# Transposing the normed activations by DMA on the SP queue instead of by TensorE and ScalarE

## The chip, the cores and the metric

The kernel is written instruction by instruction for the engines of a Trainium2 chip and runs as the same program on all 8 of its cores, each with its own share of the batch and its own copy of the weights' traffic. No data passes between the cores. The metric is the device time in microseconds of the slowest core, the median over several executions. A profile and a trace of one execution on its slowest core (core 6) are at hand; all times below that are not medians come from that one.

## The reference

A decoder trunk of 4 layers works on a prompt of 8 x 2048 tokens and a sample group of 128 x 8 tokens, 1024 channels wide. A core has one prompt sequence and 128 sample tokens: 17 tiles of 128 tokens. A layer is:

```
h = rmsnorm(x, g_pre_mix)
z = h @ w_in                      (1024 -> 4608: a 512 | u 1024 | v 1024 | gate_a 1024 | gate_b 1024)
A = per_group_linear(trailing_mean(a) - a) * pool_scale @ w_branch_a
B = (gelu(u) * (tril(W_s) layernorm(gelu(v)) + b_s)) @ w_branch_b
x = x + rmsnorm((sigmoid(gate_a) * A + sigmoid(gate_b) * B) @ w_out, g_post_mix)
x = x + rmsnorm(relu(rmsnorm(x, g_pre_ffn) @ w_up)^2 @ w_down, g_post_ffn)
```

Outputs are the two x of the last layer and three small states (pooling rows and normalised v rows).

## The kernel before

**Phases.** The 17 tiles form three blocks: 0 and 1 of six tiles, 2 of five (four of the prompt, one of samples). For each layer the program runs the mixer of blocks 0, 1, 2 (`mix_phase`, L587) and then the channel mixer of blocks 0, 1, 2 (`ffn_phase`, L969). These are called mix0, mix1, mix2, ffn0, ffn1, ffn2 here. Nearly all products go through `proj_group` (L322, the matmul in L329): 8 matmuls of 128 x 128 by 384 or 512 columns into one of 6 rotating PSUM banks.

**Weights.** They arrive as 360 slabs of 128 x 4096 bf16, converted from float32 by the DMA, each issued from POOL (`pump`, L291, the DMA in L296) as soon as one of four slots (`wslot`) has been released by the last product that read it.

**x and h.** x lives in DRAM (yp, ys) between phases. The result of a phase is left in `oT`, six tiles of 128 tokens x 1024, float32, tokens on partitions. `boundary_steps` (L439) then makes for each tile: the square sum (L341, ScalarE), `post1` (L425, VectorE: scale and gain), the load of the old x into one of five `xin` buffers (`xload`, L434), `post2` (L428: the addition in L430 on VectorE, then the store of x, an SP DMA), `make_h` (L379: gain and scale on VectorE into one of two bf16 buffers `htok`, in L383 with the scale, in L387 without) and `trans_h` (L389).

**trans_h.** The products need h with channels on partitions, in `hT` (128 x 8 x 2176, bf16). `trans_h` has TensorE transpose the eight 128 x 128 blocks of a tile against an identity (L396) into one of two auxiliary PSUM banks, and ScalarE copies the bank into `hT` (L400). There are 136 such calls: 17 tiles at the start and, per layer, 17 after the mixer and (in all but the last) 17 after the channel mixer.

**Order.** Each engine runs its own instructions in program order, and the program is written out by Python. `Sched.op` (L58) puts the waits that the data need ahead of each instruction (the wait itself is in L83). A DMA of `Sched.dma` (L98) goes to the SP queue, takes the next of ten semaphores and first waits for the DMA that had that semaphore before. The boundary work of one block is no phase of its own: `Steps.flush` appends it to a background queue (`bgq`), and `tick` (L264), called once per product group, emits so many of its steps that they are spread over the phase (`set_pace`: 80 groups in the mixer, 58 in the channel mixer); `drain_bg` emits what is left. So the boundary of mix(b) is emitted during the next phase, and so is that of ffn(b). The tiles' `make_h` follow each other every second step after a mixer (`boundary_steps` kind 0) and every step after a channel mixer (kind 1), with `trans_h` of a tile emitted together with `make_h` of the next (`h_steps`, L402). `make_h` of tile i+2 writes the buffer that `trans_h` of tile i reads.

During ffn2 of layers 0 to 2 the queue holds first the boundary of ffn1 (its six `trans_h` are the last steps) and behind it `prep_steps(l + 1)` (L496): four SP loads (w_sp, b_sp, ln_b, w_pg), VectorE casts (L511, L512), and products on TensorE (L526, L540, L555) with a VectorE operation behind each, all for the next layer's spatial gating.

**Start.** The six tiles of block 0 are loaded, squared, scaled, turned into h and transposed one after the other (L1072 to L1079) before the first product; mix0 of layer 0 reads them at once, tiles 0 to 2 with its first four groups, tiles 3 to 5 with the next four. The other 11 tiles go through `init_steps` (L413) in the background of mix0 of layer 0. Small loads for constants and for `prep_steps(0)` stand behind the six tiles in the program.

Of the kernel before, what the change touches and what calls it, by code (L numbers as in the profile page):

```python
# [8 lines left out]
BF16 = mybir.dt.bfloat16  # L9
I32 = mybir.dt.int32  # L10
AF = mybir.ActivationFunctionType
# [17 lines left out]
NRING = 10  # L29
# [5 lines left out]
class Sched:  # L35
# [62 lines left out]
    def dma(self, reads, writes, out, in_):  # L98
        i = self.ring
        self.ring = (self.ring + 1) % NRING  # L100
        key = ("d", i)
        prev = (key, self.val[key])
        return self.op("sp", reads, writes, lambda e: e.dma_start(out=out, in_=in_), semkey=key, inc=16,
                       extra=(prev,) if prev[1] > 0 else ())

    def finish(self):
# [6 lines left out]
def build():  # L113
# [37 lines left out]
    with es:  # L151
        S = Sched(nc, es)

        def sb(name, shape, dt):
            return es.enter_context(nc.sbuf_tensor(name, shape, dt))

        hT = sb("hT", [128, 8, NTOK], BF16)
# [3 lines left out]
        htok = [sb(f"htok{i}", [128, 1024], BF16) for i in range(2)]  # L161
# [24 lines left out]
        ident16 = sb("ident16", [128, 128], BF16)  # L186
# [19 lines left out]
        ps = [es.enter_context(nc.psum_tensor(f"ps{i}", [128, 512], F32)) for i in range(8)]  # L206
# [3 lines left out]
        def nxt(name, n):  # L210
            v = st[name]
            st[name] = (v + 1) % n
            return v
# [4 lines left out]
        def aux():  # L218
            return AUX_BANKS[nxt("aux", len(AUX_BANKS))]
# [167 lines left out]
                     lambda e: e.tensor_tensor(out=htok[qh][:, :], in0=oT[:, i, :], in1=grow[1][:], op=ALU.mult))  # L387

        def trans_h(tile, qh):  # L389
            b = aux()  # L390
            pv = ps[b][:, :].bitcast(BF16).rearrange("p (c t) -> p c t", c=8)

            def emit(e):
                last = None
                for c in range(8):
                    last = e.transpose(out=pv[:, c, :], in_=htok[qh][:, c * 128:(c + 1) * 128], identity=ident16[:])  # L396
                return last
            S.op("pe", [("htok", qh), "ident16"], [("ps", b)], emit)
            S.op("act", [("ps", b)], [("hT", tile)],
                 lambda e: e.activation(out=hT[:, :, tile * 128:(tile + 1) * 128], in_=pv, func=AF.Copy))  # L400

        def h_steps(P, at, tiles, norm, pitch):  # L402
            for i, tile in enumerate(tiles):
                q = {}

                def mk(i=i, q=q):
                    q["q"] = nxt("htok", 2)
                    make_h(i, norm, q["q"])
                P.add(at + pitch * i, mk)
                P.add(at + pitch * i + pitch, lambda tile=tile, q=q: trans_h(tile, q["q"]))  # L410
            return at + pitch * (len(tiles) - 1) + 3
# [660 lines left out]
        for i in range(6):  # L1072
            square_acc(i, ssq[:, i:i + 1], ("ssq", i))
            S.op("act", [("ssq", i)], ["rr"], lambda e, i=i: e.activation(out=rr[:, i:i + 1], in_=ssq[:, i:i + 1], func=AF.Ln,
                                                                         bias=EPS, scale=1.0 / 1024.0))
            S.op("act", ["rr"], ["rr"], lambda e, i=i: e.activation(out=rr[:, i:i + 1], in_=rr[:, i:i + 1], func=AF.Exp, scale=-0.5))
            q = nxt("htok", 2)
            make_h(i, True, q)
            trans_h(i, q)  # L1079
# [95 lines left out]
```

How the kernel before makes its waits and increments, by code:

```python
    def op(self, eng, reads, writes, emit, semkey=None, inc=1, extra=()):  # L58
        e = self.eng[eng]
        own = semkey if semkey is not None else eng
        deps = {}
        def add(d):
            if d is None:
                return
            k, v = d
            if k == eng and (eng == "pe" or not SAME_ENGINE_SYNC):
                return
            if deps.get(k, 0) < v:
                deps[k] = v
        for r in reads:
            add(self.lw.get(r))
        for w in writes:
            add(self.lw.get(w))
            for k, v in self.rd.get(w, {}).items():
                add((k, v))
        for d in extra:
            add(d)
        for k, v in deps.items():
            if self.seen[eng].get(k, 0) >= v:
                continue
            e.wait_ge(self.sems[k], v)
            self.seen[eng][k] = v
        inst = emit(e)
        self.val[own] += inc
        inst.then_inc(self.sems[own], inc)
        tick = (own, self.val[own])
        for w in writes:
            self.lw[w] = tick
            self.rd[w] = {}
        for r in reads:
            d = self.rd.setdefault(r, {})
            if d.get(own, 0) < tick[1]:
                d[own] = tick[1]
        return tick
# [9 lines left out]
    def finish(self):  # L106
        e = self.eng["sp"]
        for i in range(NRING):
            key = ("d", i)
            if self.val[key] > 0:
                e.wait_ge(self.sems[key], self.val[key])
```

## Time and profile before

| | |
|---|---|
| median of 3 runs | 3907.8 us (3907.71 to 4585.24) |
| profiled execution: span of the slowest core | 3903.9 us |
| spans of the 8 cores in it | 3884.3 to 3903.9 us |
| TensorE busy | 95%, granted clock 0.986 |
| VectorE, ScalarE, GpSimd busy | 42%, 36%, 8% |
| DMA: packets of the POOL queue, of the SP queue | 67.6%, 15.6% of the 16 DMA engines' time |

The profile puts each engine's busy time against the span, follows the chain of work that ended last back from the end, and groups instructions by source line; "PE" is TensorE's matmul, "DVE" VectorE, "ACT" ScalarE, "SPq" the queue that issues the SP DMAs. PE's idle time is some 214 us of the span; the rest of the span it multiplies.

### The profile page before, as it was taken

How to read it: one execution, taken by the hardware profiler on the slowest of the kernel's cores; microseconds unless marked ns; L12 is line 12 of the kernel's file. 1: busy time of each engine (PE TensorE's matmuls, PEld its weight loads, DVE VectorE, ACT ScalarE, POOL GpSimd, SP SyncE). 2: the span in 40 equal slices, each digit the busy share in tenths (PEclk: the TensorE clock that was granted, in tenths of full speed). 3: DMA queues.
4: the chain of work that ended last, by engine and by line, in shares of the span. 5: the costliest groups of instructions: out<-in, count | busy, mean ns of one | idle time of the engine just before them, and what ended most of it. 6: DMA issues, size and time to landing. Idle time of an engine off the chain costs nothing.

```text
span 3903.9 us, 63096 instructions; the slowest of 8 cores (3884.3 to 3903.9 us)
## 1 busy us (share of the span) xinstructions
PE 3690.1 (95%) x22132; PEld 2113.6 (54%) x22273; DVE 1657.9 (42%) x3585; ACT 1415.0 (36%) x2730; POOL 314.0 (8%) x364
## 2 busy tenths in 40 slices
PE   5999899998999989999899999999989999999997
PEld 3555554555455565455455556545555555655563
DVE  4655740414366574041335756404225474631231
ACT  3444441523334444142233443423324344342231
POOL 0000000000000000000000000000000000000000
PEclk9999999998999999999999999999999999999998
DMA  8778898879776989797987688979887778997986
GB/s 173 133 121 143 165 174 137 163 110 180 114 150 117 155 171 176 124 170 115 179 132 140 127 140 182 178 105 171 139 156 132 135 132 158 173 164 103 172 145 136
DMA packets 429109, 575.23 MB, mean 147 GB/s; under 512 B 12564, under 2 KB 375620, under 8 KB 428736
## 3 DMA queue, kind: packets, MB, share of 16 engines
q0 software_dynamic: 368256, 377.51, 67.6%
q1 hardware_dynamic: 60544, 193.67, 15.6%
q8 instruction: 186, 3.05, 0.3%
q14 instruction: 123, 1.01, 0.1%
HBM read 874.04 MB, written 75.49 MB: 243 GB/s over the span
## 4 chain that ended last, share of the span: by engine, by line
PE 85%; DVE 6%; DMA 5%; issue 3%; ACT 1%; DVEq 0%; SPq 0%; ACTq 0%; POOLq 0%
PE ps L329 83%; DMA wslot<-w_up 2%; PE ps L396 2%; DMA xin<-yp 1%; DMA wslot<-w_down 1%; DMA xin<-w_pg 1%; DVE oT L430 1%; DVE ps L876 1%; DVE R L921 1%; PE ps L869 1%; DVE htok L383 0%; DVE oT L425 0%; DVE htok L387 0%; DVE ps L936 0%; DVE R L888 0%
## 5 line engine op out<-in xcount | busy, mean ns | idle before, releaser
L329 PE MATMUL ps<-hT,wslot 128*128 128x384 bf16 (+1 forms) x11520 | 1869.4, 320 | 53.8 <-ACT R L774 31.3
L329 PEld LDWEIGHTS ps<-hT,wslot 128*128 128x128 bf16 x11520 | 1121.6, 99 | 690.1 <-issue 78.8
L329 PE MATMUL ps<-wslot,R 128*128 128x512 bf16 x5324 | 1170.0, 379 | 19.3 <-DVE ps L936 5.0
L329 PEld LDWEIGHTS ps<-wslot,R 128*128 128x128 bf16 x5440 | 531.7, 98 | 654.3 <-issue 18.6
L990 DVE TENSOR_TENSOR R<-R 128x384 bf16<-128x384 bf16 (+1 forms) x768 | 259.4, 345 | 1176.8 <-ACT R L988 1173.7
L988 ACT ACTIVATE R<-ps 128x384 bf16<-128x384 f32 (+1 forms) x768 | 359.4, 472 | 451.6 <-PE ps L329 449.8
L329 PE MATMUL ps<-R,wslot 128*128 128x384 bf16 (+1 forms) x2304 | 413.4, 317 | 14.7 <-DVE R L888 14.7
L1031 ACT ACTIVATE oT<-ps 128x512 f32<-128x512 f32 x136 | 81.2, 597 | 858.2 <-PE ps L329 858.0
L907 ACT ACTIVATE sg<-ps 128x384 bf16<-128x384 f32 (+1 forms) x384 | 180.1, 473 | 466.5 <-PE ps L329 296.4
L329 PEld LDWEIGHTS ps<-R,wslot 128*128 128x128 bf16 x2304 | 223.4, 98 | 141.9 <-issue 17.7
L341 ACT ACTIVATE sqj<-oT 128x1024 bf16<-128x1024 f32 x267 | 280.5, 1051 | 33.2 <-DVE oT L430 33.2
L329 PE MATMUL ps<-wslot,hT 128*128 128x512 bf16 x1063 | 235.1, 379 | 1.3
L400 ACT ACTIVATE hT<-ps 128x1024 bf16<-128x1024 bf16 x136 | 139.2, 1024 | 137.1 <-PE ps L396 136.8
L296 POOL DMA_DIRECT2D wslot<-w_in x108 | 95.0, 880 | 1125.2 <-PE ps L329 1066.7
L430 DVE TENSOR_TENSOR oT<-oT,xin 128x1024 f32<-128x1024 f32 x136 | 165.7, 1219 | 41.4 <-DMA xin<-yp 40.0
L425 DVE SCALAR_TENSOR_TENSOR oT<-oT,rr,grow 128x1024 f32<-128x1024 f32 x136 | 172.9, 1278 | 4.4 <-ACT rr L1018 2.9
L329 PEld LDWEIGHTS ps<-wslot,hT 128*128 128x128 bf16 x1088 | 106.1, 98 | 124.2
L396 PE MATMUL ps<-ident,htok 128*128 128x128 bf16 x1088 | 86.9, 225 | 84.3 <-DVE htok L383 71.5
L296 POOL DMA_DIRECT2D wslot<-w_down x96 | 83.9, 874 | 967.5 <-PE ps L329 874.6
L921 DVE TENSOR_TENSOR R<-ps,sg 128x384 bf16<-128x384 f32 x192 | 101.8, 530 | 134.2 <-PE ps L329 90.6
L936 DVE TENSOR_TENSOR ps<-ps,sg 128x384 f32<-128x384 f32 x192 | 104.1, 542 | 128.5 <-PE ps L329 123.9
L966 ACT ACTIVATE oT<-ps 128x512 f32<-128x512 f32 x136 | 81.2, 597 | 200.1 <-PE ps L329 186.8
(101 smaller groups left out, 1744.5 us busy)
## 6 DMA issues: line engine op xcount, KB each, us to landing
wslot<-w_in POOLq DMA_DIRECT2D x108, 1024.0 KB, 10.3
wslot<-w_up POOLq DMA_DIRECT2D x96, 1024.0 KB, 11.2
wslot<-w_down POOLq DMA_DIRECT2D x96, 1024.0 KB, 11.1
yp<-oT SPq DMA_DIRECT2D x128, 512.0 KB
xin<-yp SPq DMA_DIRECT2D x112, 512.0 KB
wslot<-w_bb POOLq DMA_DIRECT2D x24, 1024.0 KB, 12.9
wslot<-w_out POOLq DMA_DIRECT2D x24, 1024.0 KB, 12.3
wslot<-w_ba POOLq DMA_DIRECT2D x12, 1024.0 KB, 9.5
```

The lines of the kernel that those rows point to most:

```text
L296: S.op("pool", [], [("wslot", s)], lambda e, dst=dst, src_ap=src_ap: e.dma_start(out=dst, in_=src_ap), semkey=("w", s), inc=16)
L329: last = e.matmul(ps[b][:, 0:N], lhsT=lhs_fn(k), rhs=rhs_fn(k), start=(start and k == 0), stop=(stop and k == kc - 1))
L341: lambda e: e.activation(out=sqj[q][:, :], in_=oT[:, i, :], func=AF.Square, accum_out=dst))
L396: last = e.transpose(out=pv[:, c, :], in_=htok[qh][:, c * 128:(c + 1) * 128], identity=ident16[:])
L400: lambda e: e.activation(out=hT[:, :, tile * 128:(tile + 1) * 128], in_=pv, func=AF.Copy))
L425: lambda e: e.scalar_tensor_tensor(out=oT[:, i, :], in0=oT[:, i, :], scalar=rr[:, i:i + 1], in1=grow[0][:], op0=ALU.mult, op1=ALU.mult))
L430: lambda e: e.tensor_tensor(out=oT[:, i, :], in0=oT[:, i, :], in1=slot[1][:], op=ALU.add))
L907: lambda e: e.activation(out=sgring[q][:, 0:N], in_=ps[b][:, 0:N], func=AF.Sigmoid))
L921: lambda e: e.tensor_tensor(out=B2[:, j, n0:n0 + N], in0=ps[b][:, 0:N], in1=sgring[q][:, 0:N], op=ALU.mult))
L936: lambda e: e.tensor_tensor(out=ps[b][:, 0:N], in0=ps[b][:, 0:N], in1=sgring[q][:, 0:N], op=ALU.mult))
L988: lambda e: e.activation(out=fT[:, j, n0:n0 + N], in_=ps[b][:, 0:N], func=AF.Relu))
L990: lambda e: e.tensor_tensor(out=fT[:, j, n0:n0 + N], in0=fT[:, j, n0:n0 + N], in1=fT[:, j, n0:n0 + N], op=ALU.mult))
```

## The change

`trans_h` issues one transposing DMA on the SP queue that reads the `htok` buffer and writes the tile's place in `hT`. The eight TensorE transposes, the PSUM bank and the ScalarE copy are no longer there. The new DMA takes its semaphore from the same ring of ten as all SP DMAs and waits as they do.

```diff
+    def dma_turn(self, reads, writes, out, in_):
+        i = self.ring
+        self.ring = (self.ring + 1) % NRING
+        key = ("d", i)
+        prev = (key, self.val[key])
+        return self.op("sp", reads, writes, lambda e: e.dma_start_transpose(out=out, in_=in_), semkey=key, inc=16,
+                       extra=(prev,) if prev[1] > 0 else ())
...
         def trans_h(tile, qh):
-            b = aux()
-            pv = ps[b][:, :].bitcast(BF16).rearrange("p (c t) -> p c t", c=8)
-
-            def emit(e):
-                last = None
-                for c in range(8):
-                    last = e.transpose(out=pv[:, c, :], in_=htok[qh][:, c * 128:(c + 1) * 128], identity=ident16[:])
-                return last
-            S.op("pe", [("htok", qh), "ident16"], [("ps", b)], emit)
-            S.op("act", [("ps", b)], [("hT", tile)],
-                 lambda e: e.activation(out=hT[:, :, tile * 128:(tile + 1) * 128], in_=pv, func=AF.Copy))
+            S.dma_turn([("htok", qh)], [("hT", tile)], hT[:, :, tile * 128:(tile + 1) * 128], htok[qh][:, :])
```

## Rows read from the trace of the kernel before

**Rows 1.** The page: span, busy time, and DMA queues (packets, MB, share).
```profile
span 3903.9 us, 63096 instructions; the slowest of 8 cores (3884.3 to 3903.9 us)
...
PE 3690.1 (95%) x22132; PEld 2113.6 (54%) x22273; DVE 1657.9 (42%) x3585; ACT 1415.0 (36%) x2730; POOL 314.0 (8%) x364
...
q0 software_dynamic: 368256, 377.51, 67.6%
q1 hardware_dynamic: 60544, 193.67, 15.6%
```

**Rows 2.** The page: the chain that ended last, by line.
```profile
PE ps L329 83%; DMA wslot<-w_up 2%; PE ps L396 2%; DMA xin<-yp 1%; DMA wslot<-w_down 1%; DMA xin<-w_pg 1%; DVE oT L430 1%; DVE ps L876 1%; DVE R L921 1%; PE ps L869 1%; DVE htok L383 0%; DVE oT L425 0%; DVE htok L387 0%; DVE ps L936 0%; DVE R L888 0%
```

**Rows 3.** Groups by line: busy us, mean ns | idle before, releaser.
```profile
L400 ACT ACTIVATE hT<-ps 128x1024 bf16<-128x1024 bf16 x136 | 139.2, 1024 | 137.1 <-PE ps L396 136.8
...
L396 PE MATMUL ps<-ident,htok 128*128 128x128 bf16 x1088 | 86.9, 225 | 84.3 <-DVE htok L383 71.5
```

**Rows 4.** Timeline of PE, mix0 of layer 0: start, us, and idle before.
```profile
177.03 0.61 PE L396 MATMUL ps<-ident,htok 128*128 128x128 bf16 x8
177.48 1.46 PE L329 MATMUL ps<-R,wslot 128*128 128x384 bf16 x8
```

**Rows 5.** Waits of PE: us in total, times, longest.
```profile
PE ps L396 <- DVE htok L383: 71.5, 16, 14.8
```

**Rows 6.** Timeline of PE, start of the program.
```profile
14.84 1.01 PE L396 MATMUL ps<-ident,htok 128*128 128x128 bf16 x8 [14.84 <-DVE htok L383]
...
36.98 1.01 PE L396 MATMUL ps<-ident,htok 128*128 128x128 bf16 x8 [4.61 <-DVE htok L383]
...
43.37 4.30 PE L329 MATMUL ps<-hT,wslot 128*128 128x384 bf16 x16
```

**Rows 7.** Timeline of PE, ffn2 of layer 0 and of layer 2.
```profile
907.50 1.01 PE L396 MATMUL ps<-ident,htok 128*128 128x128 bf16 x8 [8.72 <-DVE htok L383]
...
930.09 0.68 PE L526 MATMUL ps<-ident,xin 128*128 128x128 f32 x4
...
939.29 0.58 PE L540 MATMUL ps<-WmT,rep 128*128 128x128 bf16 x4 [5.04 <-DVE WmT L531]
...
2837.20 1.01 PE L396 MATMUL ps<-ident,htok 128*128 128x128 bf16 x8 [9.87 <-DVE htok L383]
```

**Rows 8.** Timeline of SP, ffn2 of layer 0: start, us of issuing.
```profile
900.64 0.50 SPq L103 DMA_DIRECT2D xin<-w_sp  x1
...
906.04 0.38 SPq L103 DMA_DIRECT2D xin<-w_pg  x1
906.46 9.01 SPq L103 DMA_DIRECT2D grow<-g_post_ffn  x1
```

**Rows 9.** The chain in order of time, ffn2 of layer 0.
```profile
906.04 30.91 DMA xin<-w_pg
```

**Rows 10.** The tile wslot: its DMAs from issue to landing.
```profile
DMA to landing us min/median/max: 7.9/10.8/53.5
```

**Rows 11.** The tile htok in stretches: ns min/median/max, first and last start us.
```profile
L383 DVE SCALAR_TENSOR_TENSOR htok<-oT,rr,grow x6: 1274/1274/1275, 120.0 to 137.6; 128x1024 bf16<-128x1024 f32 x6
...
L383 DVE SCALAR_TENSOR_TENSOR htok<-oT,rr,grow x5: 1279/1279/1280, 170.2 to 180.3; 128x1024 bf16<-128x1024 f32 x5
...
L383 DVE SCALAR_TENSOR_TENSOR htok<-oT,rr,grow x6: 1278/1279/1284, 906.1 to 920.3; 128x1024 bf16<-128x1024 f32 x6
...
L383 DVE SCALAR_TENSOR_TENSOR htok<-oT,rr,grow x5: 1279/1279/1280, 1134.6 to 1149.7; 128x1024 bf16<-128x1024 f32 x5
...
L387 DVE TENSOR_TENSOR htok<-oT,grow x6: 1218/1218/1220, 1252.5 to 1301.5; 128x1024 bf16<-128x1024 f32 x6
...
L387 DVE TENSOR_TENSOR htok<-oT,grow x6: 1216/1218/1221, 1414.4 to 1456.1; 128x1024 bf16<-128x1024 f32 x6
```

**Rows 12.** Stretches of mix0 and ffn0, layer 1: engines busy us, clock, DMA share, GB/s.
```profile
1100.00:1120.00 20.00, 19.67 (x135) 11.96 (x134) 17.59 (x31) 6.07 (x13) 1.75 (x2) 1.00 0.50 92
...
1462.00:1560.00 98.00, 95.67 (x586) 55.82 (x586) 40.42 (x88) 47.84 (x92) 8.74 (x10) 1.00 0.99 175
```

## The prediction

> **What bounds the kernel now.** I read the page's head first: TensorE is busy for 3690 of 3904 us [rows 1], and the chain of waits, followed back from the end, lies on it: 83% on the products of line 329, 2% on the transposes of line 396 [rows 2]. Time that leaves TensorE's program leaves the total, as long as nothing else comes late. The reader should next see that the DMA engines are no spare resource: the packets of the weights (POOL's queue) take 67.6% of the 16 engines' span and those of SP's queue 15.6%, 83% together [rows 1], and in stretches with x traffic it is nearly all (0.99 in ffn0 of layer 1, [rows 12]). The third view is the timelines around `make_h` and `trans_h`, for there the order of the queues decides.
>
> **What the change removes.** 136 groups of eight transposes and 136 copies. In the middle of a full TensorE program a group costs the distance to the next product: 177.48 - 177.03 = 0.45 us [rows 4], so 136 x 0.45 = 61 us (the chain's 2% is of that size [rows 2]; the 86.9 us of [rows 3] counts overlapping matmuls). The 139 us of copies [rows 3] are on ScalarE, busy 36% [rows 1], which has idle time behind every product: nothing, except at the start. TensorE's waits for `htok`, 71.5 us in 16 [rows 5], also leave its program. Of them 14.8 + 4 x about 4.5 = 33 are at the start [rows 6], three of 8.7 to 9.9 with some tenths behind them, 29 in all, in ffn2 of layers 0 to 2 [rows 7], 9 elsewhere. The start and ffn2 I price as a whole below; outside them go (136 - 6 - 18) x 0.45 = 50 us and the 9 us of waits: **-59 us**.
>
> **What it adds: one landing time, d.** Each `trans_h` becomes an SP DMA; its cost in time is d, from issue to landing. They go through one queue, so I take them one behind the other. Then with the first `make_h` starting at s and lasting 1.3 us, tile i lands at s + 1.3 + (i+1)d, and `make_h` of tile i+2, which overwrites the buffer, starts no earlier. VectorE stands in order behind that wait, SP behind the wait for `htok`.
>
> No row shows a transposing DMA. By shape it has 128 rows x 8 blocks = 1024 pieces of 256 B, 64 for each DMA engine, as many as a weight slab has (1024 pieces of 1 KB). A slab takes 7.9 us at the least and 10.8 in the median [rows 10]. The only other row with pieces so short is w_sp (1024 of 512 B): behind it SP needs 9.0 us to issue one load [rows 8]. From below: by bytes alone a quarter of a slab's 7.9, 2.0 us. From above: the w_pg load, 30.9 us to landing behind other loads [rows 9]. I take **d = 8 us**, the slab's least, since the count of pieces is the same and the other queue is busy most of the time; the ends stay for the range.
>
> A page of the Trainium skill, "VectorE: DVE Perf Modes", section "The three transpose paths", gives 1309 ns for the DMA transpose of a 128 x 128 bf16 block; no row here can show it. Eight blocks would be an estimated 10.5 us, and the sum below would come to some 4207 us.
>
> **The terms, with d = 8:**
>
> - *Start.* The first `make_h` ends at 14.7, the sixth tile lands at 14.7 + 6 x 8 = 62.7. Before, products start at 43.4 [rows 6], and those that need tiles 3 to 5 at about 50. **+13**.
> - *The other 11 tiles, in mix0 of layer 0.* Six `make_h` from 120.0 to 137.6, five from 170.2 to 180.3 [rows 11]. The sixth would start at 121.3 + 32 = 153.3, the fifth of the others at 171.5 + 24 = 195.5: 15.7 + 15.2. In such stretches VectorE has 17.6 of 20 us busy [rows 12] and frees the PSUM banks, so I count its delay as TensorE's: **+31**.
> - *mix0 of layers 1 to 3.* Five `make_h` from 1134.6 to 1149.7 [rows 11]; the fifth would start at 1135.9 + 24 = 1159.9: 10.2 late, three times. **+31**.
> - *mix1 and mix2.* Six `make_h` in 49 and 42 us [rows 11], with stores and loads of x between them on the same queue. SP's packets take 15.6% of 3904 = 609 us for 193.67 MB [rows 1], 3.15 us a MB, so four pairs of 0.5 MB cost 13 us. mix1: 1253.7 + 32 + 13 = 1298.7, before 1301.5: nothing. mix2: 1415.6 + 32 + 13 = 1460.6 for 1456.1, 4.5 late, four times: **+18**.
> - *ffn0, ffn1.* Here VectorE is 40% busy [rows 12] and owes TensorE only squares that are read in the next stage: 0, as long as it catches up there.
> - *ffn2 of layers 0 to 2.* This is the dearest place. The loads of w_sp to w_pg are emitted behind the six `trans_h`. Before, SP had only x stores in front of them and issued w_sp at 900.6, while the first `make_h` starts only at 906.1 [rows 8, 11]; w_pg landed at 906.0 + 30.9 = 937.0, 36 us after, and TensorE went on at 939.3 [rows 7 to 9]. Now the sixth `make_h` starts at 907.4 + 32 = 939.4, ends at 940.7, and w_sp can be issued only then. I give w_pg 30 us from there (the x stores that were ahead of it are gone): 970.7, 34 late. The 8.7 us wait that goes does not help, because TensorE then only stands earlier at line 526. **+101** for three layers.
> - *The DMA engines.* 136 transposes take between 136 x 2.0 us (7%) and 136 x 7.3 us (25%; 7.3 is a slab's packets, 67.6% of 3904 / 360) of their time beside the 83%. The weights run up to three slabs ahead, which hides most of it: **+10**, and the rest is a rival.
>
> Sum: -59 + 13 + 31 + 31 + 18 + 101 + 10 = +145 on the profiled span of 3903.9; the median of the runs is 3.9 above that span, so 4053 us.
>
> **Rivals.**
>
> 1. *Quick DMAs, not slower.* If bytes set the price, d is a quarter of a slab's median, 2.7 us, `make_h` keeps its pace everywhere, and it decides below d = 5. The six tiles at the start land by about 30 (-20), the mixers lose nothing, ffn2 still loses 921.6 + 30 - 937 = 14.6 three times, because of SP's order: -59 - 20 + 44 = -35, **3873 us**; with w_pg landing in 20 us it would be 3843. For it: 256 KB is little. Against: the queue behind w_sp. The Trainium skill, "Advanced Engine Details and Errata", section "X-Bar Transpose (TRN2)", says that transposing DMAs are as fast as regular ones, which would be this case; no run here shows it.
> 2. *Gains and delays cancel.* d = 5: start -5, init +10, mix0 +4, ffn2 (907.4 + 20 + 1.3 + 30 - 937) x 3 = +65; with -59 that is +15, **3923 us**.
> 3. *The DMA engines become the bound.* If each transposed piece costs as much as a slab's packet or more, the occupancy is 83 + 25 = 108%, and a queue that is never empty makes d long. With d = 14: start +49, init +73, mix0 +85, mix1 +85, mix2 +114, ffn2 +173, engines +10, less 59: +530, **4438 us**. For it: 0.99 in [rows 12]; against: weights run ahead, and the later stretches of a phase have room.
>
> **How the numbers follow.** The forecast (d of 7 to 10.5, that is 4000 to 4210 us) has 0.45, rival 1 0.20, rival 2 0.17, rival 3 0.18. Two per cent, 78 us, is about what a measurement can tell from no change. Faster by that needs under 3830, beyond rival 1's sum, and gets 0.08 of its chance; the other 0.12, rival 2 and 0.03 at the lower edge of the forecast are within 2%: 0.32; slower 0.60. The range of 8 in 10 goes from 3850 to 4550: it takes in rivals 1 to 3 at their sums and leaves out the ends beyond.
>
> **What would show it.** Right: no group at line 396, ScalarE some 139 us less busy; SP's issues of the transposing DMA about 8 us apart where they follow each other; VectorE waiting ahead of lines 383 and 387 for a DMA that reads `htok`; in ffn2 w_sp issued some 33 us after the first `make_h` ends, and TensorE idle at line 526 or 540 for about 30 us there; a higher DMA share. Wrong: transposes that land within 3 us, `make_h` at its old pace, w_sp issued within 20 us of the end of the first `make_h` (rival 1); weight slabs that land late all along and TensorE waiting for `wslot` (rival 3).

## The result and the profile after

The changed kernel takes 4008.9 us (median of 4 runs, 4001.4 to 4014.3), 1.0262 times the 3907.8 of the kernel before (95% interval 1.0247 to 1.0277): slower, 44 us under the forecast of 4053 and inside its range. The times of experiments below are medians of undisturbed runs.

The page of the changed kernel, its head, its queues and its chain by line (rows 1 and 2 of before):

```profile
span 4008.9 us, 61195 instructions; the slowest of 8 cores (3977.6 to 4008.9 us)
...
PE 3671.5 (92%) x21044; PEld 2066.3 (52%) x21185; DVE 1642.8 (41%) x3585; ACT 1278.5 (32%) x2594; POOL 313.8 (8%) x364
...
q0 software_dynamic: 368256, 377.51, 65.9%
q1 hardware_dynamic: 204160, 229.34, 23.3%
...
PE ps L337 73%; DMA hT<-htok 9%; DMA xin<-yp 1%; DVE ps L934 1%; DVE oT L428 1%; DVE R L919 1%; DMA wslot<-w_down 1%; DVE htok L391 1%; DVE ps L874 1%; DVE oT L423 1%; DMA xin<-w_pg 1%; PE ps L867 0%; SPq L103 0%; DVE R L937 0%; DVEq L83 0%
```

The work went where the change sends it: ScalarE has 136.5 us less (1415.0 in [rows 1]), line 396 is gone, and SP's queue has 143616 packets more, 1056 for each of 136 DMAs. In time of the 16 DMA engines that is 23.3% of 4008.9 less 15.6% of 3903.9, 325 us, or 2.4 us a DMA. POOL's queue, the weights, took 65.9% of 4008.9 = 2642 us, before 67.6% of 3903.9 = 2639: their packets became no slower, and a slab lands after 11.1 us in the median (10.8 in [rows 10]). The chain, 83% on products before, has 9% on the new DMA.

Where the waits are now, by the tile htok and by the waits of TensorE (us in total, times, longest; rows 5 of before):

```profile
L111 SPq DMA_TRANSPOSE hT<-htok x136: 1231/2124/9927, 15.3 to 3598.9; - x136
...
  DMA hT<-htok: 358.5, 59
```

```profile
PE ps L524 <- DMA xin<-w_sp: 71.7, 3, 27.6
PE ps L337 <- DVE R L937: 66.1, 25, 5.7
```

VectorE stands 358.5 us before `make_h`, for a DMA that still reads the buffer. TensorE sees it in two forms: it waits for VectorE in the mixers (in the kernel before the same line, 939 there, ended no wait over a microsecond in mix1 of layer 1) and for w_sp in ffn2.

To see where the time went I cut the trace by stages. A stage ends when POOL issues the fourth slab after its last one, which is when TensorE has released that last slab; for mix1 of layer 1 of the changed kernel these are two rows of POOL's timeline:

```profile
1216.22 0.88 POOL L304 DMA_DIRECT2D wslot<-w_in  x1 [9.48 <-PE ps L337]
...
1381.42 0.88 POOL L304 DMA_DIRECT2D wslot<-w_in  x1 [9.49 <-PE ps L337]
```

165.2 us, where the kernel before had 157.1 (from 1178.85 to 1335.91). All stages so, each profiled execution; "before" as us per stage (mean), the others as the sum of their differences from it over the stages named (e2, e3, e5 and e10 stand in the text). Each column is the slowest core of its run. In ffn2 that core of the kernel before stands 8 to 14 us above its others over the three layers, so the last row gives the median of the eight cores:

| stages | before, each | after | e1 | e4 | e6 | e7 | e8 | e9 | e11 | e12 |
|---|---|---|---|---|---|---|---|---|---|---|
| mix0, layer 0, with the start | 212.0 | +15.2 | +4.8 | +23.3 | +15.9 | +0.5 | +1.0 | +4.1 | +0.7 | +21.6 |
| mix0, 3 layers | 153.0 | +3.9 | -6.7 | +22.8 | +1.5 | +0.1 | +0.2 | -6.7 | 0.0 | +10.0 |
| mix1, 4 layers | 156.8 | +33.5 | -12.7 | -14.8 | +33.1 | -2.0 | -0.4 | -10.2 | -0.2 | +34.0 |
| mix2, 4 layers | 147.0 | +36.1 | -10.2 | +9.6 | +27.3 | +2.3 | -0.8 | -7.3 | +3.6 | +24.8 |
| ffn0, 4 layers | 169.7 | -14.5 | -2.2 | -14.5 | -12.5 | -6.1 | -0.9 | -6.3 | -0.8 | -14.0 |
| ffn1, layers 0 to 2 | 171.9 | -17.3 | -17.3 | -17.3 | -17.3 | -17.3 | +0.1 | -17.3 | 0.0 | -17.3 |
| ffn2, layers 0 to 2 | 164.2 | +47.3 | +41.0 | +35.2 | +39.3 | -7.8 | +39.8 | -62.4 | -20.1 | -30.0 |
| the same, median of the cores | 160.8 | +49.4 | +40.0 | +52.5 | +41.6 | -0.4 | +49.9 | -55.3 | -15.1 | -20.9 |

So "after" gains 32 us in ffn0 and ffn1 and loses 136 elsewhere.

**Mixers.** SP's timeline in mix1 of layer 1, where six tiles are turned:

```profile
1303.57 0.34 SPq L103 DMA_DIRECT2D yp<-oT  x1
1304.00 0.76 SPq L103 DMA_DIRECT2D xin<-yp  x1
1304.92 5.29 SPq L111 DMA_TRANSPOSE hT<-htok  x1
1313.90 0.34 SPq L103 DMA_DIRECT2D yp<-oT  x1
1314.30 6.71 SPq L111 DMA_TRANSPOSE hT<-htok  x1
```

and VectorE's and TensorE's of the same stretch:

```profile
1289.88 1.22 DVE L395 TENSOR_TENSOR htok<-oT,grow 128x1024 bf16<-128x1024 f32 x1
...
1303.31 1.22 DVE L395 TENSOR_TENSOR htok<-oT,grow 128x1024 bf16<-128x1024 f32 x1
...
1322.58 1.23 DVE L395 TENSOR_TENSOR htok<-oT,grow 128x1024 bf16<-128x1024 f32 x1 [8.82 <-DMA hT<-htok]
```

```profile
1325.09 2.72 PE L337 MATMUL ps<-R,wslot 128*128 128x384 bf16 x8 [4.76 <-DVE R L937]
```

The first tile is ready at 1291.1, but its transpose is issued at 1304.9: in SP's program it stands behind the next tile's store of x, which waits for VectorE, and behind a load. The third `make_h` needs that buffer and waits 8.8 us; VectorE's other work stands behind it, and TensorE idles 4.8. The six `make_h` take 62 us (1289.9 to 1351.7), before 49 ([rows 11]). Over mix1 and mix2 of all layers TensorE stands idle 134 us, before 76. That is 58 us of a loss of some 91 (the table's 69.6 and the 21.6 of 48 groups of transposes that are gone); in the rest it multiplies more slowly, as the last section shows.

**ffn2** of layer 0, SP, then VectorE, then TensorE:

```profile
928.34 31.25 SPq L111 DMA_TRANSPOSE hT<-htok  x6
959.64 0.57 SPq L103 DMA_DIRECT2D xin<-w_sp  x1
...
961.46 0.39 SPq L103 DMA_DIRECT2D xin<-w_pg  x1
```

```profile
926.93 1.28 DVE L391 SCALAR_TENSOR_TENSOR htok<-oT,rr,grow 128x1024 bf16<-128x1024 f32 x1
...
941.50 1.28 DVE L391 SCALAR_TENSOR_TENSOR htok<-oT,rr,grow 128x1024 bf16<-128x1024 f32 x1 [11.42 <-DMA hT<-htok]
948.08 1.28 DVE L391 SCALAR_TENSOR_TENSOR htok<-oT,rr,grow 128x1024 bf16<-128x1024 f32 x1 [5.02 <-DMA hT<-htok]
955.48 1.28 DVE L391 SCALAR_TENSOR_TENSOR htok<-oT,rr,grow 128x1024 bf16<-128x1024 f32 x1 [5.91 <-DMA hT<-htok]
...
972.28 0.43 DVE L509 CAST wpg<-xin 128x512 bf16<-128x512 f32 x1 [12.64 <-DMA xin<-w_pg]
```

```profile
964.18 1.08 PE L524 MATMUL ps<-ident,xin 128*128 128x128 f32 x4 [25.35 <-DMA xin<-w_sp]
...
974.52 0.58 PE L538 MATMUL ps<-WmT,rep 128*128 128x128 bf16 x4 [3.58 <-DVE WmT L529]
```

By VectorE's waits the first transpose lands 13.2 us after its issue, the next 6.6 and 7.4 later; w_sp is issued behind the sixth, and TensorE idles 29 us (before 8.7 + 5.0, [rows 7]). w_pg lands 10.8 us after its issue, before 30.9 ([rows 9]).

The start, TensorE (rows 6 of before):

```profile
45.04 4.21 PE L337 MATMUL ps<-hT,wslot 128*128 128x384 bf16 x16 [45.04 <-DMA hT<-htok]
55.91 0.31 PE L1095 MATMUL ps<-ident,xin 48*128 48x48 f32 x1 [6.65 <-DMA xin<-pool_scale]
```

Products start 1.7 us later than before, and then wait for a small load that SP issued at 54.3, behind the six transposes.

### The profile page after: what moved, and what is told of

Same layout as the page of the kernel before. It is cut to its first block, busy times and chain, and to the rows that moved or that the text cites. A ratio compares the mean times of both kernels' runs of the same rounds, so it can differ in the third digit from the quotient of the medians.

```text
span 4008.9 us, 61195 instructions; the slowest of 8 cores (3977.6 to 4008.9 us)
## 1 busy us (share of the span) xinstructions
PE 3671.5 (92%) x21044; PEld 2066.3 (52%) x21185; DVE 1642.8 (41%) x3585; ACT 1278.5 (32%) x2594; POOL 313.8 (8%) x364
## 3 DMA queue, kind: packets, MB, share of 16 engines
q0 software_dynamic: 368256, 377.51, 65.9%
q1 hardware_dynamic: 204160, 229.34, 23.3%
## 4 chain that ended last, share of the span: by engine, by line
PE 74%; DMA 12%; DVE 8%; issue 4%; SPq 1%; ACT 1%; DVEq 0%; ACTq 0%; POOLq 0%
PE ps L337 73%; DMA hT<-htok 9%; DMA xin<-yp 1%; DVE ps L934 1%; DVE oT L428 1%; DVE R L919 1%; DMA wslot<-w_down 1%; DVE htok L391 1%; DVE ps L874 1%; DVE oT L423 1%; DMA xin<-w_pg 1%; PE ps L867 0%; SPq L103 0%; DVE R L937 0%; DVEq L83 0%
## 5 line engine op out<-in xcount | busy, mean ns | idle before, releaser
L337 PEld LDWEIGHTS ps<-hT,wslot 128*128 128x128 bf16 x11520 | 1133.6, 99 | 768.4 <-issue 148.7
L337 PE MATMUL ps<-wslot,R 128*128 128x512 bf16 x5324 | 1179.7, 382 | 30.0 <-DVE ps L934 14.4
L988 DVE TENSOR_TENSOR R<-R 128x384 bf16<-128x384 bf16 (+1 forms) x768 | 249.2, 344 | 1018.7 <-ACT R L986 1017.9
L337 PE MATMUL ps<-R,wslot 128*128 128x384 bf16 (+1 forms) x2304 | 426.4, 324 | 75.6 <-DVE R L937 62.4
L395 DVE TENSOR_TENSOR htok<-oT,grow 128x1024 bf16<-128x1024 f32 x68 | 83.1, 1222 | 211.2 <-DMA hT<-htok 211.2
L304 POOL DMA_DIRECT2D wslot<-w_up x96 | 84.0, 875 | 877.9 <-PE ps L337 877.9
L391 DVE SCALAR_TENSOR_TENSOR htok<-oT,rr,grow 128x1024 bf16<-128x1024 f32 x68 | 87.1, 1281 | 159.2 <-DMA hT<-htok 147.3
```

Source lines behind the costliest of these rows:

```text
L304: S.op("pool", [], [("wslot", s)], lambda e, dst=dst, src_ap=src_ap: e.dma_start(out=dst, in_=src_ap), semkey=("w", s), inc=16)
L337: last = e.matmul(ps[b][:, 0:N], lhsT=lhs_fn(k), rhs=rhs_fn(k), start=(start and k == 0), stop=(stop and k == kc - 1))
L391: lambda e: e.scalar_tensor_tensor(out=htok[qh][:, :], in0=oT[:, i, :], scalar=rr[:, i:i + 1], in1=grow[1][:], op0=ALU.mult, op1=ALU.mult))
L988: lambda e: e.tensor_tensor(out=fT[:, j, n0:n0 + N], in0=fT[:, j, n0:n0 + N], in1=fT[:, j, n0:n0 + N], op=ALU.mult))
```

## The experiments

Theory W: the loss is order. VectorE's program waits for transposes through two buffers, and SP's queue puts transposes behind stores and loads behind transposes. Rival T: the traffic itself delays weights and x. Rival P: it is the transposing that makes these DMAs slow.

**e1_htok4**, four buffers:

```diff
-        htok = [sb(f"htok{i}", [128, 1024], BF16) for i in range(2)]
+        htok = [sb(f"htok{i}", [128, 1024], BF16) for i in range(4)]
...
-                    q["q"] = nxt("htok", 2)
+                    q["q"] = nxt("htok", 4)
...
```

> The changed kernel with four htok buffers for two. Theory W (the loss is VectorE standing in program order behind the transposing DMA of two tiles before, and what SP carries behind it; the traffic itself is cheap): VectorE's waits for htok, 358 us in 59, fall under 60 us; mix1 and mix2, which lost 8 us each, get back most of it, ffn2 part of its 16; 3880 to 3930 us. Rival T (traffic: 136 x 1024 more pieces on the DMA engines delay the weights and x): VectorE's waits fall but TensorE then waits elsewhere, 3980 us or more.

Measured 3906.2 us, ratio to the kernel before 0.9994 (0.998 to 1.0009), as W had it. VectorE's waits for the DMA fall from 358.5 to 77.3 us in 13, over the 60 expected, and all 13 lie before line 391. Mixers (but for the start), ffn0 and ffn1 are all faster than before; ffn2 keeps +41, and its waits are no smaller (71.7 in the changed kernel):

```profile
PE ps L524 <- DMA xin<-w_sp: 86.0, 3, 31.0
```

**e4_emit**, `trans_h` emitted in the step of its `make_h`:

```diff
                     make_h(i, norm, q["q"])
+                    trans_h(tile, q["q"])
-                P.add(at + pitch * i + pitch, lambda tile=tile, q=q: trans_h(tile, q["q"]))
```

> The changed kernel with trans_h emitted in the same step as make_h, so on SP ahead of the next tile's x store and load, which wait for VectorE. Theory W with the queue's order as the cause: mix1 and mix2 (8 and 9 us lost per layer) get back over half, VectorE's waits for htok fall by a third or more, 3950 to 3970 us. If only the number of buffers and the DMA's own length count: within 10 us of 4009. If the x loads, now behind the transposes, are what comes late: above 4015.

3948.9 us, ratio 1.0112 (1.0092 to 1.0132), just under the 3950 to 3970 expected. mix1 gets back all it lost with two buffers still: in layer 1 the first transpose is issued right behind its `make_h` (which began at 1291.3), and VectorE waits 0.6 us there instead of 20.1.

```profile
1292.74 1.30 SPq L111 DMA_TRANSPOSE hT<-htok  x1
...
1306.69 0.34 SPq L103 DMA_DIRECT2D yp<-oT  x1
```

```profile
1338.49 1.22 DVE L395 TENSOR_TENSOR htok<-oT,grow 128x1024 bf16<-128x1024 f32 x1 [0.65 <-DMA hT<-htok]
```

So in mix1 the late issue on SP is what makes two buffers too few; with four (e1) it does no harm. mix2 keeps +9.6 of 36.1. mix0 of layers 0 to 2 got 8 us worse than in the changed kernel; TensorE waits more for VectorE's line 934 (34.7 us in all, 14.4 in the changed kernel); why stays open.

**e2_prep**, the loads of ffn2 ahead of its transposes, and **e3_start**, the small loads of the start ahead of the first six:

```diff
+                if mid is not None:
+                    P.add(e - 2, mid)
...
-            P.add(0, ld_wsp)
+            if not loaded:
+                P.add(0, lambda: prep_load(l, sl))
...
```

```diff
+        S.dma([], ["trilT"], trilT[:], c_tril)
...
+        S.dma([], [pstk], pst[32:48, 0:128], pool_scale.rearrange("l (c p) -> (l c) p", p=128))
         S.op("dve", ["ident"], ["ident16"], lambda e: e.tensor_copy(out=ident16[:], in_=ident[:]))
...
```

> The changed kernel with the four loads w_sp, b_sp, ln_b, w_pg of ffn2 issued on SP ahead of the boundary's six transposing DMAs instead of behind them. If ffn2's loss (16.8, 12.0, 18.4 us in layers 0 to 2) is SP's order, it goes, with the 25 us wait at the products of L524 and with what stood in the kernel before as well: 16 to 24 us three times, 3940 to 3960 us. If it is traffic (the loads land late wherever they stand), ffn2 stays within 4 us of what it was, 3995 us or more.

> The changed kernel with the start's small loads (trilT to pool_scale) issued ahead of the six transposing DMAs. If TensorE's 6.7 us wait for pool_scale at 55.9 is SP's order, it goes, and the result is about 4002 us (7 less). If the sixth transpose sets the start all the same, no change within 2 us.

e2 missed in full, e3 in what it expected of the start. e2: 4011.7 us (one run), ffn2 +46.6 in three layers, as much as without it. The loads go out in time, and the transposes stand behind them. SP, then VectorE, then TensorE:

```profile
934.09 0.53 SPq L103 DMA_DIRECT2D xin<-w_pg  x1
936.55 39.70 SPq L111 DMA_TRANSPOSE hT<-htok  x6
```

```profile
967.44 1.28 DVE L391 SCALAR_TENSOR_TENSOR htok<-oT,rr,grow 128x1024 bf16<-128x1024 f32 x1 [29.16 <-DMA hT<-htok]
```

```profile
978.46 0.58 PE L541 MATMUL ps<-WmT,rep 128*128 128x128 bf16 x4 [25.08 <-DVE WmT L532]
```

The first transpose, behind the four loads, holds its buffer for 30.9 us from its issue to the third `make_h` (13.2 in the changed kernel), and TensorE waits 25 us for VectorE instead of w_sp. Each order hands the delay to an engine that works in order. e3: 4004.0 us, ratio 1.0254 (1.0224 to 1.0283), near the time expected but within noise of the change, and mix0 of layer 0 is no shorter (+16.3). The wait for pool_scale is gone, but the first product starts at 49.8 instead of 45.0 us: pool_scale, which goes into the same tile as the load of ln_g before it (issued at 9.7), is issued only at 30.4, and the transposes wait behind (from 30.9; 15.3 without the edit).

**e6_plain**, the same 1024 pieces of 256 B copied without transposing:

```diff
-        return self.op("sp", reads, writes, lambda e: e.dma_start_transpose(out=out, in_=in_), semkey=key, inc=16,
+        return self.op("sp", reads, writes, lambda e: e.dma_start(out=out, in_=in_), semkey=key, inc=16,
...
-            S.dma_turn([("htok", qh)], [("hT", tile)], hT[:, :, tile * 128:(tile + 1) * 128], htok[qh][:, :])
+            S.dma_turn([("htok", qh)], [("hT", tile)], hT[:, :, tile * 128:(tile + 1) * 128],
+                       htok[qh][:, :].rearrange("p (c t) -> p c t", c=8))
```

> The changed kernel with a plain DMA of the same 1024 pieces of 256 B into the same places, so h is left untransposed in its buffer. Rival P (transposing makes a DMA long): VectorE's waits for htok fall to a third or less, 3900 to 3950 us. If it is the pieces, two buffers and the queue's order alone: within 10 us of 4009.

3991.3 us, ratio 1.0214 (1.0184 to 1.0244): 18 us less than the change, 83 still lost: outside both ranges expected, near the second. Its copies cost the DMA engines 19.7% of 3990.5 less the 609 us of before = 177 us, 1.3 us each where a transpose takes 2.4. In ffn2 of layer 0 they were issued from 931.68, and VectorE could go on at

```profile
945.57 1.28 DVE L391 SCALAR_TENSOR_TENSOR htok<-oT,rr,grow 128x1024 bf16<-128x1024 f32 x1 [12.16 <-DMA hT<-htok]
952.28 1.28 DVE L391 SCALAR_TENSOR_TENSOR htok<-oT,rr,grow 128x1024 bf16<-128x1024 f32 x1 [5.16 <-DMA hT<-htok]
```

13.9 us after the issue and 6.7 later, as with transposes. P is a small part, 18 us of 101: it is not the transposing that sets d.

**e7_ffn01**, DMA only for the tiles turned in ffn0 and ffn1, TensorE and ScalarE for the rest. These are 38 of 136 by the trace (20 in ffn0, 18 in ffn1); the expectation counted 44:

```diff
+        def trans_h(tile, qh, turn=False):
+            if turn:
+                S.dma_turn([("htok", qh)], [("hT", tile)], hT[:, :, tile * 128:(tile + 1) * 128], htok[qh][:, :])
+                return
             b = aux()
...
-                h_steps(P, p + 5, tiles, False, 2)
+                h_steps(P, p + 5, tiles, False, 2, tiles[0] == 12)
-                h_steps(P, e + 3, tiles, True, 1)
+                h_steps(P, e + 3, tiles, True, 1, tiles[0] == 0)
```

> The transposing DMA only for the boundaries that are emitted in ffn0 and ffn1 (44 tiles of 136), TensorE products and copies for all others as before. If the gains seen there (3.1 to 3.9 us in ffn0, 5.7 in ffn1 of layers 0 to 2) are owed to the change alone and not to what is late elsewhere: ffn0 and ffn1 keep them, the other phases stand as before within 1 us, 3876 to 3882 us. If they come from work that other phases had put off, 3900 or more.

3878.4 us, ratio 0.9933 (0.9913 to 0.9952): as expected in total. The gain of ffn1 is the change's own. ffn0 shows 6.1 of the 14.5:

```profile
PE ps L337 <- DMA wslot<-w_up: 7.8, 4, 2.5
```

These four waits, one in each ffn0, are absent in the changed kernel. That its slower mixers gave the weights time to run ahead is likely, but no run tests it. The 7.8 us less in ffn2 are no gain: by the median of the cores it is 0.4.

**e8_extra**, the kernel before with a transposing DMA that nobody needs beside each of the 130 `trans_h` behind the start (the expectation counted 119):

```diff
                 P.add(at + pitch * i + pitch, lambda tile=tile, q=q: trans_h(tile, q["q"]))
+                P.add(at + pitch * i + pitch, turn_junk)
```

> The kernel before plus, beside each trans_h of the background (119), a transposing DMA of 128 x 1024 bf16 into buffers that nothing reads: the added DMAs' traffic and their issue on SP, with no wait of VectorE on them. Theory W: traffic and issue are cheap, 3910 to 3930 us. Rival T: 3970 to 4010 us, as much as the change cost.

3946.3 us, ratio 1.0109 (1.0086 to 1.0132), between the two ranges. The stages tell them apart: mixers, ffn0 and ffn1 are within 1 us of before in the mean, so the traffic is free there. ffn2 is 39.8 us longer, by the median of the cores 49.9 (49.4 with the change), though `make_h` waits for no DMA transpose here: w_sp again goes out behind six transposes, at 929.89 (before 900.64, [rows 8]):

```profile
905.45 24.39 SPq L111 DMA_TRANSPOSE junk<-bb  x6
929.89 0.56 SPq L103 DMA_DIRECT2D xin<-w_sp  x1
```

**e5_all**: e1, e2, e3 and e4 together.

> The changed kernel with four htok buffers, trans_h emitted with make_h, the loads of ffn2 and those of the start ahead of the transposing DMAs. Theory W: all that was lost in mix1, mix2 and ffn2 comes back and the 59 us gained stay: 3830 to 3850 us, faster than the kernel before. Rival T (traffic): 3950 us or more whatever the order.

3921.3 us (one run): neither range. The mixers gain as in e1 (25.8 us in all, there 24.8), ffn2 keeps +37 (it has e2's order), and ffn0 loses 22 in four layers, where TensorE now comes to weights that have not landed: 6.0 us for `wslot` in ffn0 of layer 1. The mixers' speed alone does not make this, for e1's ffn0 gains 2.2; why the slabs land late here stays open.

**e9_early**: four buffers, and the preparation out of the transposes' way. The four loads are issued in ffn1 once its boundary is drained, with half a stage to land; casts and products come at the head of ffn2, ahead of its boundary.

```diff
             drain_bg()
+            if mid is not None:
+                mid()
...
-                if bi == 2 and l + 1 < DEPTH:
-                    prep_steps(l + 1)
-                ffn_phase(l, bi)
+                sl = {}
+                ahead = bi == 1 and l + 1 < DEPTH
+                ffn_phase(l, bi, (lambda: prep_load(l + 1, sl)) if ahead else None)
+                if ahead:
+                    prep_steps(l + 1, sl)
```

> The changed kernel with four htok buffers, and the next layer's preparation taken out from behind the transposing DMAs of ffn2: the four loads w_sp to w_pg are issued in ffn1 once its boundary is drained, and the casts and products that use them are emitted at the head of ffn2, ahead of the boundary's steps. Theory Q (what is left of the loss with four buffers is ffn2, where the loads stand in one queue with six transposing DMAs, either before or behind them): the waits of 26.8 to 31.0 us at L524 go, ffn2 falls from 177 to 180 us to 150 to 160, in all 3845 to 3865 us. Rival T (the transposing DMAs' traffic delays the weights in ffn2): ffn2 stays above 170, 3890 us or more.

**e11_before**, the same move in the kernel before:

> The kernel before (TensorE transposes, two htok buffers) with the same move of the preparation as in e9_early. It tells what of a gain there is owed to the move alone. The waits of 8.7 to 9.9 us for htok and of 1.1 to 5.0 us for WmT in ffn2 go: 10 to 15 us three times, 3862 to 3878 us. If the transposing DMAs with four buffers gain what the mixers and ffn1 showed in e1_htok4, e9_early is 10 to 25 us below this one; if their gain only comes from the move, the two are equal within 5 us.

**e12_two**, the same move in the changed kernel, two buffers:

> e9_early with two htok buffers, that is the changed kernel with the preparation's move alone. If the two parts of the loss are separate (mixers by the buffers, ffn2 by the order of the loads), ffn2 falls from 176 to 184 us to 143 to 150 and the mixers stay 8 us a block too long: 3890 to 3920 us. If the buffers matter in ffn2 too (VectorE, standing behind the third to sixth make_h, owes TensorE the squares that the down products read), ffn2 stays at 155 to 170 with a wait of TensorE for R of 10 us or more: 3930 to 3975 us.

e9: 3810.7 us (3798.8 to 3824.4), ratio 0.9736 (0.9648 to 0.9824): faster than both kernels, beyond what was expected; whether by more than 2% the interval leaves open. ffn2 is 62 us shorter in three layers than in the kernel before, 55 by the median of the cores. Rival T is out as the main cause: the traffic is all there. e11, the move alone: 0.9979 (0.9926 to 1.0032), not told from the kernel before and less than expected; in the profiles, 18.6 us (3903.9 to 3885.3). So the DMA transposes with four buffers are worth most of the 107 us between the spans of e9 (3797.3) and the kernel before. Four buffers with TensorE's transposes were not run; in the traces of the kernel before and of e11 `make_h` never waits for a transpose, so nothing there asks for more buffers. TensorE in e11, ffn2 of layer 0, and SP and VectorE in e9 at the same place show why:

```profile
928.75 1.01 PE L396 MATMUL ps<-ident,htok 128*128 128x128 bf16 x8 [9.73 <-DVE htok L383]
```

```profile
917.72 36.16 SPq L111 DMA_TRANSPOSE hT<-htok  x6
```

```profile
930.92 1.28 DVE L391 SCALAR_TENSOR_TENSOR htok<-oT,rr,grow 128x1024 bf16<-128x1024 f32 x1 [8.55 <-DMA hT<-htok]
939.64 1.28 DVE L391 SCALAR_TENSOR_TENSOR htok<-oT,rr,grow 128x1024 bf16<-128x1024 f32 x1 [7.17 <-DMA hT<-htok]
```

A transpose on TensorE makes the whole product stream wait for `make_h`; with DMAs the waiting is on SP, whose six issues spread over 36 us, and in ffn2 of layer 0 of e9 TensorE's one wait is 1.8 us. Of the 42 us that e9 is ahead of e11 in ffn2, e11's waits for htok make 28 (8.7 to 9.7 in each layer) and the 18 groups of transposes 8, at [rows 4]'s 0.45. The transposes are no quicker (8.7 us between the two `make_h` shown): VectorE still waits for them, TensorE does not.

e12: 3935.1 and 3947.4 us, the time of the second case expected. ffn2 falls to 154.2, not to the 143.4 of e9, with 23.1 us of waits for VectorE's squares in three layers; mix1 and mix2 stay 8.5 and 6.2 us a stage too long. Buffers and the move each count, in ffn2 both.

```profile
PE ps L337 <- DVE R L992: 23.1, 3, 9.0
```

**e10_start**, e9 with the first six tiles turned by TensorE:

```diff
-            trans_h(i, q)
+            trans_h(i, q, False)
```

> The same as e9_early, with the first six tiles of the start turned by TensorE and ScalarE as in the kernel before (all 130 others by DMA). If the start's loss is the six DMAs in series and the small loads behind them on SP: mix0 of layer 0 falls by 5 to 8 us, 3838 to 3860 us. If TensorE only waits later for the background's first steps: within 2 us of e9_early.

3816.1 and 3830.1 us, ratio 0.9756 (0.9645 to 0.9867): not told apart from e9. In the profile it splits by cores: mix0 of layer 0 ends between 207.3 and 210.7 us on cores 0 to 3, 6 and 7 (e9: 213.4 to 217.3 on all eight), some 6 us earlier as expected, but at 227 on cores 4 and 5. Of those, core 5 in the stretches 60 to 120 and 120 to 150 us (columns as in rows 12):

```profile
60.00:120.00 60.00, 57.39 (x304) 30.58 (x303) 35.87 (x94) 27.37 (x53) 3.38 (x4) 0.87 0.68 112
120.00:150.00 30.00, 29.77 (x177) 17.08 (x175) 26.78 (x53) 5.40 (x11) 1.75 (x2) 0.81 0.62 91
```

The clock granted there was 0.87 and 0.81 (e9's core 5: 1.00 in both), on a core that was busy without a break before (15.0 of the 15 us up to 60); no run tells whether the edit has to do with it.

## Why the prediction came out right, and which terms did not

The total was right by luck: errors of both signs met. By its own terms, with the gains put to their stages, mix1 and mix2 should have come out 4 us shorter and came out 70 longer, and all the rest 148 us longer and came out 36 longer. The range, 700 us wide, held the sums of all three rivals too. Point by point:

- *d = 8 us, one behind the other.* Right in size as the distance of two landings where the queue was busy: 6.6 and 7.4 us in ffn2, about 7 at the start. From issue to landing the first one took 13.2 us in ffn2; the prediction had one number for both. In mix0 the issues are 4.5 to 5.3 us apart (132.4, 136.9, 142.2, 146.7 in layer 0). The choice by the count of pieces held better than the one by bytes (rival 1). e6 shows that it is not the transposing: without it the DMAs land at the same distance. Pieces and bytes it cannot tell apart, for it has the same of both. The 9.0 us of [rows 8], held against quick DMAs, are the issue of a load behind four others, of which w_sp is only the first. By the Trainium skill, "VectorE: DVE Perf Modes", "The three transpose paths", it would be an estimated 10.5 us; the distances disagree. The Trainium skill, "Advanced Engine Details and Errata", "X-Bar Transpose (TRN2)", says that transposing DMAs are as fast as regular ones: landing agrees in ffn2, while the engines' time does not (2.4 against 1.3 us) and neither, by 18 us, does the kernel's.
- *Start, +13, and the other 11 tiles, +31.* Too much: with the 5 us of 11 transposed tiles taken off, that made some +39 for mix0 of layer 0, measured +15.2. Products started 1.7 us later and then waited 6.7 for pool_scale, a wait the prediction had not seen. The transposes of the 11 tiles went out at most 7.5 us apart within each train, mostly 2 to 5, and VectorE stood only 8.6 us.
- *mix0 of layers 1 to 3, +31.* Too much: the five `make_h` took 20.0 us (1169.9 to 1189.9), not 25.3; measured +3.9, with some 7 gained on transposes.
- *mix1 "nothing", mix2 +18.* This is the step that failed. Measured +69.6 net, which with the 21.6 us of 48 transposed tiles is about +91. The sum let a tile's transpose begin when its `make_h` ends and counted x's DMAs as 13 us of queue; 46 us from first to last `make_h` fitted into 49. But `trans_h` is emitted with the next tile's `make_h`, behind a store that waits for VectorE: the first transpose went out 15 us after its `make_h` began, and the 46 became 62. The section on the order says so of `trans_h`; the prediction did not carry it onto SP. e4 shows it for mix1; in mix2 it gives back 26 us of 47 (the 36.1 and 10.8 of transposes gained), and the rest stays open.
- *ffn0, ffn1 nothing lost.* Right: -31.8 with the gains.
- *ffn2, +101.* The mechanism was right and told by its rows: w_sp went out 32.7 us after the first `make_h` began, and TensorE idled 29 us. The size was not: +47.3. The mis-sized number is the 30 us from w_sp to w_pg's landing, measured 12.6 from w_sp's issue (959.64) to the cast (972.28). The 30.9 of [rows 9] was measured behind three stores of x; those had gone by. With 12.6 the term is 34 - 17.4 = 16.6 a layer, close to the 15.8 measured.
- *DMA engines, +10; rival 3.* Nothing: e8 adds almost the same traffic (130 of 136 DMAs), and no stage but ffn2 moves, where the loads' place in the queue does it: with the same traffic and the loads moved, e9's ffn2 is shorter than before.

## What to carry to other kernels

Moving work from a compute engine to a DMA queue trades its time for a latency: look first at what stands behind it in that queue and at who must not overwrite its source, in the program's order and not in the order of the data. Here 101 us of loss became a gain of 2.6% (95% interval 1.8 to 3.5) with two more buffers and four loads issued a stage earlier. And do not put a load in the same queue just ahead of or just behind such a train of DMAs when an engine in order waits for either.

## What the hardware showed that was not expected

- A transposing DMA of 128 x 1024 bf16 takes 1.2 us to issue at the least, 2.1 in the median and up to 9.9, where a plain one of the same pieces takes 0.6 in the median:

```profile
L111 SPq DMA_DIRECT2D hT<-htok x136: 593/599/3364, 14.8 to 3572.5; - x136
```

- TensorE's waits cost more than their length. In mix2 of layer 1 the granted clock is 0.94 in the changed kernel and 0.98 before:

```profile
1381.00:1541.00 160.00, 135.47 (x865) 85.26 (x867) 91.33 (x204) 57.37 (x121) 12.22 (x15) 0.94 0.99 167
```

```profile
1336.00:1483.00 147.00, 131.36 (x905) 85.32 (x906) 91.95 (x204) 62.97 (x127) 12.31 (x15) 0.98 0.85 164
```

TensorE is busy 4 us longer with 40 fewer instructions. What differs are waits for VectorE, 8.6 us in two for line 937 in this stretch, which the kernel before does not have. The trace's record of the clock puts them side by side: in the kernel before it is at the lower of its two levels (1.2 of 2.4 GHz) once, for 6.8 us, from late in a wait of 7.7 us for ScalarE on. In the changed kernel it is so at the same wait, and twice more: for 3.4 us right behind the wait of 4.9 us that ends at 1491.6, and for 10.2 us from late in the wait of 3.7 us that ends at 1516.8. Over mix1 and mix2 of all layers the lower level stands for 109 us, before 41.
